# Reordering the gate's product, the squares and the activation step in a two-layer retention / latent-attention / MLP kernel

## The chip, the cores and the metric

The kernel runs on the 8 cores of one Trainium2 chip. Each core takes one element of the batch of 8 and all the weights, and the cores exchange nothing. The metric is the device time of the slowest core in microseconds (us).

## What is computed

Two layers over 2048 latent tokens and 256 context tokens of width 1024. The core of the reference:

```python
hx = modulate(rmsnorm(x, norm_mix[l]), sh1, sc1)
hc = modulate(rmsnorm(h, norm_mix[l]), csh1, csc1)
ox, oc = token_mix(hx, hc, w_in[l], ...)          # retention, latent attention, pooling, one output projection
x = x + g1 * ox
x = x + g2 * sq_relu_mlp(modulate(rmsnorm(x, norm_mlp[l]), sh2, sc2), w_ff1[l], w_ff2[l])
# inside token_mix, the retention branch: 4 heads of 64, chunks of 128 tokens, both directions
s = jnp.einsum('bnihd,bnjhd->bnhij', qc, kc) * d_in
o = jnp.einsum('bnhij,bnjhe->bnihe', s, vc) + jnp.einsum('bnihd,hi,bnhde->bnihe', qc, w_q, s_start)
ret = jax.nn.silu(g) * head_norm(o)               # g: the gate's product, hx @ w_in[:, 768:1024]
def sq_relu_mlp(h, w1, w2): return jnp.square(jax.nn.relu(h @ w1)) @ w2
```

The six modulation vectors of a layer come from silu(c) @ w_ada[l], a matrix of 1024 x 6144. The context stream stops after the first layer's MLP.

## The kernel before

**Layout.** Channels lie on partitions and tokens along the free axis. The residual stream X (float32) and its normed copy H (bf16) stay in SBUF for the whole run. The 2304 tokens are cut into five blocks: block 0 is the 256 context tokens, blocks 1 to 4 have 512 tokens each. Products go to eight PSUM banks of 128x512 float32 (psS is six of them, psO and psT one each), and a bank is written again only when its reader has released it.

**Order.** There is no scheduler. Three planners, mix_plan, attention_plan and mlp_plan, write lists of steps; the programs of the five engines walk the same list, each doing its own share of each step, and wait on semaphores. So the list is the order of the work on every engine at once, and an engine that stands at a step waits there although a later one is ready. The function merge interleaves several lists evenly by position. The steps that matter here:

- G (b, i): the i-th quarter of the squares of block b, on ACT (sqn from X). E (b): on PE the sum of the squares over channels (eight matmuls, psS from sqn and ones), then on ACT two operations that make rsn, the reciprocal root. P (b, c): on DVE X times scale times rsn (tmp or tmpn), then on ACT the shift into H, eight of them for a block. There are two tmp buffers and a single sqn buffer.
- f1 (it, f): eight matmuls W x H of job it, then relu on ACT (rl, two buffers), then the square on DVE (h, two sets). f2 (it, oc): four matmuls W x h, then on DVE the update of X. A job is one of 8 slices of the 4096 hidden channels with one block. There are 40 jobs in the first layer and 32 in the second. Iteration it holds f1 of job it and f2 of job it-1; block norms lie beside the first and the last iterations.
- T and W: transposes of the last attention block into psT with their copy to mixA, and its output projection, at the head of the MLP.
- A (j): one twelfth of the second layer's modulation, on PE with a 1 MB weight tile wadaB (two buffers), in the first layer's MLP. POOL issues its load, and POOL's list also holds the loads of the MLP's weights.
- In the retention loop, for a block b with nxt the next one: S, four groups of score products from qT and kT, each followed on DVE by a mask product (SD); q and qs, the next block's queries and their rotation (rawq, t, qT); g, the gate's product from H and Wg; og, on ACT three operations on eg and on DVE one product; o, the outputs; var, their variance, and mr, on DVE four products that make mixR; w, eight products of mixR with WoutR and their updates of X; K, eight small products that make attention keys, copied by ACT.

The order of the loop for a middle block is S, K 0 and 1, w 0 and 1, og, o, w 2 and 3, q and var and the rest of w, qs, mr, g of the next block with K 2 and 3 between, K 4 to 7, and S of the next block.

Of the kernel before, what the change touches and what calls it, by code (L numbers as in the profile page):

```python
# [13 lines left out]
T = 2304  # L14
# [64 lines left out]
def mix_plan(l, qblocks):  # L79
# [15 lines left out]
    for b in range(5):  # L95
        main = [("k", b, 0), ("k", b, 1)] + ([("ks", b, 0), ("ks", b, 1)] if b else [])
        if b == 4:
            main.append(("L", "lk"))
        main += [("vu", b, tb) for tb in tiles_of(b)]
        if l == 0:  # L100
            nrm = ([("E", b + 1, "mix")] + norm_parts(b + 1, "mix") if b < 4 else []) + ([("G", b + 2, i, "mix") for i in range(4)] if b < 3 else [])
        elif b == 0:
            nrm = [("E", 3, "mix")] + norm_parts(3, "mix")
        elif b == 1:
            nrm = [("G", 4, i, "mix") for i in range(4)] + [("E", 4, "mix")]
        else:
            nrm = norm_parts(4, "mix") if b == 2 else []
        out += merge(main, states(b - 1) if b else [], nrm)
        if l == 0 and b in (1, 2):
            out.append(("A", 3 + b))  # L110
# [36 lines left out]
    out += queries(qblocks[0]) + [("g", qblocks[0], 0), ("g", qblocks[0], 1)]  # L147
    for i, b in enumerate(qblocks):
        nxt = qblocks[i + 1] if i + 1 < nq else None
        w = [("w", qblocks[i - 1], oc) for oc in range(8)] if i else []  # L150
        out += [("S", b, cp, par) for cp in range(len(tiles_of(b)) // 2) for par in range(2)] + keys(b, 0, 1) + w[0:2]
        out += [("og", b, 0), ("og", b, 1), ("o", b, 0), ("o", b, 1)] + w[2:4]
        if nxt:
            out += [("q", nxt, 0)] + w[4:5] + [("var", b, 0), ("var", b, 1)] + w[5:6] + [("q", nxt, 1)] + w[6:8]
            out += [("qs", nxt, 0), ("qs", nxt, 1), ("mr", b, 0), ("mr", b, 1), ("g", nxt, 0)] + keys(b, 2, 3) + [("g", nxt, 1)] + keys(b, 4, 5, 6, 7)
        else:
            V = [("Vt", kt) for kt in range(NT)]
            out += [("L", "uq"), ("L", "outm")] + V[0:2] + [("var", b, 0), ("var", b, 1)] + w[4:8] + V[2:6]
            out += [("mr", b, 0), ("mr", b, 1)] + keys(b, 2, 3, 4) + V[6:8] + keys(b, 5, 6, 7)
            out += [("w", b, oc) for oc in range(8)] + V[8:]  # L160
# [60 lines left out]
def mlp_plan(blocks, final):  # L221
# [7 lines left out]
    steps = merge([("T", last, 0), ("T", last, 1)] + [("W", last, oc) for oc in range(6)], norm_parts(blocks[0], "mlp"))  # L229
    ada = [] if final else [("A", j) for j in range(12)]  # L230
    for it in range(len(jobs) + (0 if final else 1)):
# [27 lines left out]
        if 0 <= done and (final or done < 3):  # L259
            steps.append(("E", blocks[done], nm))  # L260
# [18 lines left out]
def build_nc():  # L279
# [236 lines left out]
    def pe_program(e, s):  # L516
# [226 lines left out]
        def transposes(l, bi, half):  # L743
            nq = BLK[bi][1] // 128
# [7 lines left out]
            rel[7] = [("dve", ("T", l, bi, half))]  # L752

        def projection(l, bi, oc, b):
# [4 lines left out]
            if oc == 0:  # L759
                e.wait_ge(*s.at("dve", ("T", l, bi, 1)))  # L760
# [116 lines left out]
    def act_program(e, s):  # L877
# [171 lines left out]
        for l in range(2):  # L1049
# [20 lines left out]
            for st in steps:  # L1070
                if st[0] in ("P", "G", "E"):
# [19 lines left out]
    def dve_program(e, s):  # L1091
# [217 lines left out]
        for l in range(2):  # L1309
# [37 lines left out]
            jobs, steps = MPLAN[l]  # L1347
            for st in steps:
                if st[0] == "T":
                    channels(l, st[1], st[2])  # L1350
                elif st[0] == "W":
# [12 lines left out]
                elif st[0] == "f1":  # L1364
                    _, it, f, b = st
                    n = BLK[jobs[it][1]][1]
                    if f == 0 and it >= 2:
                        e.wait_ge(*s.at("pe", ("f2", l, it - 2, 7)))
# [403 lines left out]
```

## Time and profile before

| | |
|---|---|
| median of 3 runs | 2377.03 us (2373.45 to 2482.9) |
| the profiled execution, its own time | 2379.07 us |
| its span, slowest core (core 5) | 2377.5 us; the eight cores 2364.7 to 2377.5 |
| PE busy | 2013.1 us, 85% of the span |
| DVE busy | 1197.9 us, 50% |
| ACT busy | 1111.5 us, 47% |
| POOL busy | 187.8 us, 8% |
| mean granted clock | 0.946 |

PE stands for TensorE's matmuls, DVE for VectorE, ACT for ScalarE, POOL for GpSimd. The profile follows core 5. In its time the first mix runs to about 383 us, the first attention to 684, the first MLP to 1304, the second mix to 1567, the second attention to 1856 and the second MLP to the end. Where an engine idled, a bracket behind the instruction says how long, and which engine and tile released it.

### The profile page before, as it was taken

To read this page: it belongs to the slowest core of one execution; us is meant where nothing else is said; L and a number is where in the kernel's file an instruction comes from. 1 tells how busy PE (TensorE), PEld (TensorE's weight loads), DVE (VectorE), ACT (ScalarE), POOL (GpSimd) and SP (SyncE) were. 2 spreads that over 40 slices of the span, in tenths; PEclk is the share of its full clock that TensorE was granted. 3 is DMA by queue.
4 is the path that set the end of the run, shared out by engine and by line. 5 is a ranking of instruction groups with operands and counts; after the bars stand their busy time and mean duration, and the time that the engine had idled before them with its cause. 6 is when DMAs were issued, how large, how long until landed. Compare 5 with 4: busy or idle time off the path is not lost.

```text
span 2377.5 us, 41130 instructions; the slowest of 8 cores (2364.7 to 2377.5 us)
## 1 busy us (share of the span) xinstructions
PE 2013.1 (85%) x14778; PEld 999.3 (42%) x14778; DVE 1197.9 (50%) x2032; ACT 1111.5 (47%) x1370; POOL 187.8 (8%) x243
## 2 busy tenths in 40 slices
PE   0678778999966999998996887789999779999996
PEld 0234333555533455554552333335555334444442
DVE  1455656222334666664665655642223456666657
ACT  2534346999874211112125433579998531111123
POOL 1012230000000000000000032300000000000000
PEclk9888989999987999998997998999999989999998
DMA  9523103420060443344100041120001412232004
GB/s 187 144 38 66 36 10 65 73 37 2 2 107 5 74 64 59 57 71 72 18 10 1 28 85 37 25 50 2 2 2 19 72 18 36 37 50 39 1 1 142
DMA packets 85953, 109.42 MB, mean 46 GB/s; under 512 B 8128, under 2 KB 62912, under 8 KB 85504
## 3 DMA queue, kind: packets, MB, share of 16 engines
q0 software_dynamic: 67968, 71.05, 19.9%
q1 hardware_dynamic: 17792, 35.75, 4.7%
q8 instruction: 127, 2.08, 0.4%
q14 instruction: 66, 0.54, 0.1%
HBM read 169.18 MB, written 8.39 MB: 75 GB/s over the span
## 4 chain that ended last, share of the span: by engine, by line
PE 69%; ACT 10%; DVE 9%; issue 7%; DMA 5%; POOL 1%; DVEq 0%; ACTq 0%; POOLq 0%; SPq 0%
PE psS L524 51%; PE psO L524 7%; ACT PT L884 6%; PE psT L524 6%; PE psO L804 4%; ACT sqn L884 2%; DVE X L468 2%; DMA wadaA<-w_ada 1%; DVE tmpn L1122 1%; DVE tmp L1122 1%; DMA rope<-ropeP 1%; DMA X<-xT 1%; DMA wadaB<-w_ada 1%; DVE psS L1093 1%; PE psS L699 0%
## 5 line engine op out<-in xcount | busy, mean ns | idle before, releaser
L884 ACT ACTIVATE PT<-psS 128x1536 bf16<-128x1536 f32 (+1 forms) x392 | 532.6, 1480 | 50.8 <-PE psS L524 47.6
L524 PE MATMUL psS<-H,W 128*128 128x512 bf16 (+1 forms) x1968 | 424.9, 372 | 14.4 <-ACT H L884 13.0
L524 PE MATMUL psS<-h,W 128*128 128x512 bf16 (+1 forms) x1976 | 430.8, 369 | 2.6 <-ACT rl L884 1.3
L468 DVE SCALAR_TENSOR_TENSOR X<-psS,modT,X 128x512 f32<-128x512 f32 (+1 forms) x573 | 400.9, 718 | 47.5 <-PE psS L524 21.1
L884 ACT ACTIVATE rl<-psS 128x512 f32<-128x512 f32 (+1 forms) x246 | 140.6, 572 | 589.8 <-PE psS L524 585.1
L1093 DVE TENSOR_TENSOR h<-rl 128x512 bf16<-128x512 f32 (+1 forms) x288 | 190.5, 663 | 371.5 <-ACT rl L884 371.5
L524 PE MATMUL psS<-qTh,kTm 128*128 128x512 bf16 (+1 forms) x1168 | 315.5, 378 | 29.3 <-ACT PT L884 22.7
L524 PEld LDWEIGHTS psS<-H,W 128*128 128x128 bf16 x1968 | 194.3, 99 | 231.0 <-issue 28.9
L524 PEld LDWEIGHTS psS<-h,W 128*128 128x128 bf16 x1976 | 193.7, 98 | 214.1 <-issue 6.5
L804 PEld LDWEIGHTS psO<-vaug,PT 128*128 128x128 bf16 x4640 | 188.7, 97 | 116.2 <-issue 45.4
L804 PE MATMUL psO<-vaug,PT 128*128 128x65 bf16 x4640 | 205.2, 193 | 18.4 <-DVE otok L1093 13.1
L1093 DVE TENSOR_TENSOR qTh<-psT,ropeQ 128x512 bf16<-128x512 f32 (+1 forms) x72 | 47.7, 662 | 267.1 <-PE psT L524 266.9
L524 PEld LDWEIGHTS psS<-qTh,kTm 128*128 128x128 bf16 x1168 | 88.0, 97 | 94.4 <-issue 48.0
L524 PE MATMUL psS<-sqn,ones 128*128 128x512 bf16 (+1 forms) x120 | 43.7, 533 | 90.8 <-ACT sqn L884 90.8
L468 DVE SCALAR_TENSOR_TENSOR X<-psT,modT,X 128x512 f32<-128x512 f32 (+1 forms) x92 | 65.6, 714 | 73.2 <-PE psT L524 71.5
L468 DVE SCALAR_TENSOR_TENSOR X<-psO,modT,X 128x512 f32<-128x512 f32 (+1 forms) x127 | 91.0, 717 | 13.0 <-PE psO L524 8.9
L884 ACT ACTIVATE H<-tmp,modT 128x512 bf16<-128x512 f32 (+1 forms) x72 | 49.9, 698 | 72.2 <-DVE tmp L1122 72.2
L524 PE MATMUL psO<-h,W 128*128 128x512 bf16 (+1 forms) x328 | 80.8, 369 | 0.7 <-DVE X L468 0.7
L884 ACT ACTIVATE H<-tmpn,modT 128x512 bf16<-128x512 f32 (+1 forms) x80 | 53.6, 678 | 59.4 <-DVE tmpn L1122 54.4
L1508 POOL DMA_DIRECT2D W<-w_ff x16 | 14.1, 881 | 844.8 <-DVE qTh L1093 421.7
L884 ACT ACTIVATE sqn<-X 128x1024 bf16<-128x1024 f32 (+1 forms) x76 | 72.0, 1000 | 15.1 <-DMA X<-xT 11.5
L524 PE MATMUL psO<-H,W 128*128 128x512 bf16 (+1 forms) x336 | 75.3, 367 | 0.0
(276 smaller groups left out, 1936.8 us busy)
## 6 DMA issues: line engine op xcount, KB each, us to landing
W<-w_ff POOLq DMA_DIRECT2D x32, 1024.0 KB, 8.8
wadaB<-w_ada POOLq DMA_DIRECT2D x12, 1024.0 KB, 14.3
X<-xT SPq DMA_DIRECT2D x4, 2048.0 KB, 16.4
rope<-ropeR SPq DMA_DIRECT2D x16, 512.0 KB, 3.6
outT<-ost SPq DMA_DIRECT2D x32, 256.0 KB, 2.5
wadaC<-w_ada POOLq DMA_DIRECT2D x6, 1024.0 KB, 8.3
wadaA<-w_ada POOLq DMA_DIRECT2D x4, 1024.0 KB, 25.1
rope<-ropeP SPq DMA_DIRECT2D x8, 512.0 KB, 3.8
```

The source lines that it names most:

```text
L468: return e.scalar_tensor_tensor(out=X[:, oc, t0:t0 + n], in0=src, scalar=mod(l, gvi, oc, 1 if bi == 0 else 0), in1=X[:, oc, t0:t0 + n], op ...
L524: return e.matmul(out, lhsT, rhs, start=start, stop=stop)
L804: o = e.matmul(psO[:, qt * 65:(qt + 1) * 65], PT[c % 3][:, j, qt * 128:(qt + 1) * 128], vaug[:, kt, h, :], start=first and qt == 0 and j = ...
L884: return e.activation(out=out, in_=in_, func=func, **kw)
L1093: return e.tensor_tensor(out=out, in0=a, in1=b, op=op)
L1122: e.scalar_tensor_tensor(out=tmp[c % 2][:, 0:n], in0=X[:, c, t0:t0 + n], scalar=A[:, l, c, w:w + 1], in1=rsn[bi % 2][:, 0:n], op0=ALU.mult ...
L1508: e.dma_start(out=W1[g % 3][:, :, :], in_=w1[:, :, g * 512:(g + 1) * 512]).then_inc(*s.up("W1%d" % (g % 3), (l, g), 16))
```

## The change

Five edits to the planners and what follows from them:

1. Retention loop. The gate's product g of a block moves from ahead of its scores to behind them, and w 0 to 3 spread around the two halves of g. K 0 to 5 of a block now stand right behind the next block's qs, ahead of the scores, and K 6 and 7 behind the scores.
2. MLP edges. The squares G of a block stand ahead of the norm parts P of another block in the same iteration, both at the head and at the tail of the MLP, and also in the second mix, where block 3's sum E now lies at the end of the first MLP, its parts one block later, and block 4's squares one block earlier.
3. DVE's square of relu (h) is issued one f1 step later; the fourth one of a job stands behind the first two updates of the previous job's f2.
4. The copies of psT at the head of both MLPs are done by ACT instead of DVE, all transposes come first, then block norms' parts, then W.
5. The steps A start two iterations later: A j lies in iteration 8+2j instead of 6+2j.

In the first layer's mix nothing but edit 1 applies. The core of the diff:

```diff
 # mix_plan, second layer's norms
         elif b == 0:
-            nrm = [("E", 3, "mix")] + norm_parts(3, "mix")
-        elif b == 1:
-            nrm = [("G", 4, i, "mix") for i in range(4)] + [("E", 4, "mix")]
+            nrm = [("G", 4, i, "mix") for i in range(4)]
         else:
-            nrm = norm_parts(4, "mix") if b == 2 else []
+            nrm = norm_parts(b + 2, "mix") if b < 3 else []
         out += merge(main, states(b - 1) if b else [], nrm)
+        if l == 1 and b == 1:
+            out.append(("E", 4, "mix"))
 # mix_plan, retention loop
-            out += [("qs", nxt, 0), ("qs", nxt, 1), ("mr", b, 0), ("mr", b, 1), ("g", nxt, 0)] + keys(b, 2, 3) + [("g", nxt, 1)] + keys(b, 4, 5, 6, 7)
+            out += [("qs", nxt, 0), ("qs", nxt, 1), ("mr", b, 0), ("mr", b, 1)] + keys(b, 0, 1, 2, 3, 4, 5)
...
+        out += [("g", b, 0)] + w[0:2] + [("g", b, 1), ("og", b, 0)] + w[2:4] + [("og", b, 1), ("o", b, 0), ("o", b, 1)]
 # mlp_plan
-    steps = merge([("T", last, 0), ("T", last, 1)] + [("W", last, oc) for oc in range(6)], norm_parts(blocks[0], "mlp"))
+    steps = [("T", last, 0), ("T", last, 1)] + norm_parts(blocks[0], "mlp") + [("W", last, oc) for oc in range(6)]
+        if it + 2 < nb:
+            other += [("G", blocks[it + 2], i, "mlp") for i in range(4)]
         if it + 1 < nb:
             other += norm_parts(blocks[it + 1], "mlp")
-        if it + 2 < nb:
-            other += [("G", blocks[it + 2], i, "mlp") for i in range(4)]
-        if it >= nb and it % 2 == 0 and ada:
+        if it >= nb + 2 and it % 2 == 0 and ada:
             other.append(ada.pop(0))
...
+        if done >= 0:
+            other += [("G", blocks[done], i, nm) for i in range(4)]
         if done >= 1:
             other += [("F", blocks[done - 1], c) for c in range(8)] if final else norm_parts(blocks[done - 1], nm)
-        if done >= 0:
-            other += [("G", blocks[done], i, nm) for i in range(4)]
...
-        if 0 <= done and (final or done < 3):
+        if 0 <= done:
             steps.append(("E", blocks[done], nm))
 # dve_program, MLP
                 elif st[0] == "f1":
-                    e.wait_ge(*s.at("act", ("rl", l, it, f)))
-                    tt(h1[it % 2][:, f, 0:n], rl[f % 2][:, 0:n], rl[f % 2][:, 0:n], ALU.mult).then_inc(*s.up("dve", ("h1", l, it, f)))
+                    if pending:
+                        activated(l, jobs, *pending)
+                    pending = st[1:3]
                 elif st[0] == "f2":
+                    if pending and (pending[0] == it or pending[1] == 3 and oc >= 2):
+                        activated(l, jobs, *pending)
+                        pending = None
```

How it moves the instructions, at three places. First ACT in the first iteration of the first MLP, before. H from tmp are shifts (of block 0 where they are 256 wide, else of block 1), rl the relus of block 0's job, sqn the squares of block 2, rsn its roots.

```order
L884 ACTIVATE H_44<-tmp20_157,modT_52 128x512
L884 ACTIVATE rl0_155<-psS0 128x256
L884 ACTIVATE H_44<-tmp21_158,modT_52 128x512
L884 ACTIVATE H_44<-tmp20_157,modT_52 128x512
L884 ACTIVATE rl1_156<-psS0 128x256
L884 ACTIVATE H_44<-tmp21_158,modT_52 128x512
L884 ACTIVATE sqn_168<-X_43 128x1024
L884 ACTIVATE rl0_155<-psS1 128x256
L884 ACTIVATE sqn_168<-X_43 128x1024 x2
L884 ACTIVATE rl1_156<-psS1 128x256
L884 ACTIVATE sqn_168<-X_43 128x1024
L884 ACTIVATE rsn0_170<-psS1,epsb_67 128x512
```

The same place after:

```order
L885 ACTIVATE H_44<-tmp20_157,modT_52 128x256
L885 ACTIVATE H_44<-tmp21_158,modT_52 128x256
L885 ACTIVATE sqn_168<-X_43 128x1024 x4
L885 ACTIVATE H_44<-tmp20_157,modT_52 128x512
L885 ACTIVATE rl0_155<-psS0 128x256
L885 ACTIVATE H_44<-tmp21_158,modT_52 128x512
L885 ACTIVATE H_44<-tmp20_157,modT_52 128x512
L885 ACTIVATE rl1_156<-psS0 128x256
L885 ACTIVATE H_44<-tmp21_158,modT_52 128x512
```

Block 2's four squares stood behind the eighth 512-token shift and among the relus; now they stand ahead of the first of these shifts.

Next DVE in the second iteration of the same MLP (job 1 of block 1, updates of job 0), before. h are squares of relu, tmp the scaled parts of block 2, X the updates.

```order
L1093 TENSOR_TENSOR h11_154<-rl0_155 128x512
L1122 SCALAR_TENSOR_TENSOR tmp20_157<-X_43,A2_57,rsn0_170 128x512
L1093 TENSOR_TENSOR h11_154<-rl1_156 128x512
L1122 SCALAR_TENSOR_TENSOR tmp21_158<-X_43,A2_57,rsn0_170 128x512
L1093 TENSOR_TENSOR h11_154<-rl0_155 128x512
L1122 SCALAR_TENSOR_TENSOR tmp20_157<-X_43,A2_57,rsn0_170 128x512
L1093 TENSOR_TENSOR h11_154<-rl1_156 128x512
L1122 SCALAR_TENSOR_TENSOR tmp21_158<-X_43,A2_57,rsn0_170 128x512
L468 SCALAR_TENSOR_TENSOR X_43<-psS1,modT_52,X_43 128x256
```

The same place after:

```order
L1101 TENSOR_TENSOR h11_154<-rl0_155 128x512
L1101 TENSOR_TENSOR h11_154<-rl1_156 128x512
L1101 TENSOR_TENSOR h11_154<-rl0_155 128x512
L468 SCALAR_TENSOR_TENSOR X_43<-psS1,modT_52,X_43 128x256
L1130 SCALAR_TENSOR_TENSOR tmp20_157<-X_43,A2_57,rsn0_170 128x512
L468 SCALAR_TENSOR_TENSOR X_43<-psS1,modT_52,X_43 128x256
L1130 SCALAR_TENSOR_TENSOR tmp21_158<-X_43,A2_57,rsn0_170 128x512
L1101 TENSOR_TENSOR h11_154<-rl1_156 128x512
L468 SCALAR_TENSOR_TENSOR X_43<-psS1,modT_52,X_43 128x256
L1130 SCALAR_TENSOR_TENSOR tmp20_157<-X_43,A2_57,rsn0_170 128x512
```

The parts of block 2 left the squares of relu and stand now between the updates, and the fourth square stands behind two updates.

Last PE in the retention loop, from the rotation of block 2's queries to the gate, before. qT x kT are scores, ckvn x Wukv the keys K.

```order
L524 MATMUL psT<-rawq0_115,perm_47 128x512
L524 MATMUL psS1<-rawq1_116,perm_47 128x512
L524 MATMUL psS0<-H_44,Wg_87 128x512 x8
L524 MATMUL psS1<-ckvn_144,Wukv_146 64x512
L524 MATMUL psO<-ckvn_144,Wukv_146 64x512
L524 MATMUL psS0<-H_44,Wg_87 128x512 x8
L524 MATMUL psT<-ckvn_144,Wukv_146 64x512
L524 MATMUL psS1<-ckvn_144,Wukv_146 64x512 x2
L524 MATMUL psO<-ckvn_144,Wukv_146 64x512
L524 MATMUL psT<-qT0_107,kT_74 128x128 x4
```

The same place after:

```order
L524 MATMUL psS1<-rawq0_115,perm_47 128x512
L524 MATMUL psO<-rawq1_116,perm_47 128x512
L524 MATMUL psT<-ckvn_144,Wukv_146 64x512
L524 MATMUL psS1<-ckvn_144,Wukv_146 64x512 x2
L524 MATMUL psO<-ckvn_144,Wukv_146 64x512
L524 MATMUL psT<-ckvn_144,Wukv_146 64x512
L524 MATMUL psS1<-ckvn_144,Wukv_146 64x512
L524 MATMUL psS1<-qT0_107,kT_74 128x128 x4
L524 MATMUL psO<-qT0_107,kT_74 128x128 x4
L524 MATMUL psT<-qT0_107,kT_74 128x128 x4
```

Both halves of the gate's product (Wg) stood ahead of the scores; they are now out of this piece, the nearer one four rows behind its end, and the keys take their place.

## Rows read from the trace of the kernel before

**Rows 1.** The page, part 2: TensorE clock in 40 slices of 59.4 us.

```profile
PEclk9888989999987999998997998999999989999998
```

**Rows 2.** Waits of PE, whole span: us in total, times, longest.

```profile
PE psS L524 <- ACT sqn L884: 90.8, 10, 18.5
PE psS L524 <- DVE eg L1093: 30.0, 7, 4.5
```

**Rows 3.** Chain that ended last, then PE timeline: start, us, what, [idle before].

```profile
1072.23 16.56 DMA wadaB<-w_ada
...
1089.03 0.99 PE L524 MATMUL psS<-silc,wadaB 128*128 128x2 bf16 x32 [10.31 <-DMA wadaB<-w_ada]
1089.88 2.72 PE L524 MATMUL psS<-h,W 128*128 128x256 bf16 x12
```

**Rows 4.** PE timeline, start of first MLP.

```profile
698.83 3.65 PE L524 MATMUL psS<-H,W 128*128 128x256 bf16 x32 [0.95 <-DVE tmp L1122]
...
713.25 3.57 PE L524 MATMUL psS<-sqn,ones 128*128 128x512 bf16 x8 [10.77 <-ACT sqn L884]
...
718.43 5.34 PE L524 MATMUL psS<-H,W 128*128 128x512 bf16 x24
...
738.09 3.57 PE L524 MATMUL psS<-sqn,ones 128*128 128x512 bf16 x8 [7.93 <-ACT sqn L884]
...
765.21 3.24 PE L524 MATMUL psS<-sqn,ones 128*128 128x512 bf16 x8 [8.30 <-ACT sqn L884]
...
787.43 9.24 PE L524 MATMUL psS<-H,W 128*128 128x512 bf16 x32 [5.17 <-ACT H L884]
```

**Rows 5.** DVE and ACT timelines, same stretch, block 3.

```profile
759.61 0.74 DVE L1122 SCALAR_TENSOR_TENSOR tmp<-X,A,rsn 128x512 f32<-128x512 f32 x1
760.27 0.75 DVE L468 SCALAR_TENSOR_TENSOR X<-psO,modT,X 128x512 f32<-128x512 f32 x1
...
760.45 0.72 ACT L884 ACTIVATE H<-tmp,modT 128x512 bf16<-128x512 f32 x1 [0.60 <-DVE tmp L1122]
761.08 3.88 ACT L884 ACTIVATE sqn<-X 128x1024 bf16<-128x1024 f32 x4
```

**Rows 6.** PE timeline, end of first MLP into second mix.

```profile
1255.37 3.57 PE L524 MATMUL psS<-sqn,ones 128*128 128x512 bf16 x8 [5.49 <-ACT sqn L884]
...
1282.21 3.57 PE L524 MATMUL psS<-sqn,ones 128*128 128x512 bf16 x8 [8.30 <-ACT sqn L884]
...
1301.06 3.26 PE L524 MATMUL psS<-sqn,ones 128*128 128x512 bf16 x8 [7.80 <-ACT sqn L884]
...
1324.24 1.90 PE L524 MATMUL psS<-sqn,ones 128*128 128x512 bf16 x8
```

**Rows 7.** PE timeline, start of second MLP.

```profile
1871.82 7.07 PE L524 MATMUL psS<-H,W 128*128 128x512 bf16 x32 [2.69 <-ACT H L884]
...
1887.38 3.57 PE L524 MATMUL psS<-sqn,ones 128*128 128x512 bf16 x8 [8.49 <-ACT sqn L884]
...
1913.31 3.57 PE L524 MATMUL psS<-sqn,ones 128*128 128x512 bf16 x8 [8.30 <-ACT sqn L884]
...
1936.61 8.07 PE L524 MATMUL psS<-H,W 128*128 128x512 bf16 x24 [5.17 <-ACT H L884]
```

**Rows 8.** PE and DVE timelines, one block of the retention loop.

```profile
294.61 3.57 PE L524 MATMUL psS<-H,Wg 128*128 128x512 bf16 x8 [4.01 <-DVE eg L1093]
...
296.16 0.69 DVE L1093 TENSOR_TENSOR mixR<-psS,eg 128x512 bf16<-128x512 f32 x1
...
306.44 0.41 PE L691 MATMUL psS<-SD,vu 128*64 128x128 bf16 x8
...
309.13 1.89 PE L524 MATMUL psS<-H,Wq 128*128 128x512 bf16 x8
...
320.90 3.52 PE L524 MATMUL psS<-H,Wg 128*128 128x512 bf16 x8 [4.54 <-DVE eg L1093]
```

**Rows 9.** DVE timeline, last queue of final norms.

```profile
2345.22 0.75 DVE L1384 SCALAR_TENSOR_TENSOR ost<-X,AFin,rsn 128x512 f32<-128x512 f32 x1 [0.24 <-ACT rsn L884]
```

More of the change, by code:

```diff
@@ L146, in mix_plan @@
     out += keys(0, *range(8)) if l == 1 else []
-    out += queries(qblocks[0]) + [("g", qblocks[0], 0), ("g", qblocks[0], 1)]
+    out += queries(qblocks[0])
     for i, b in enumerate(qblocks):
[L149 to L152, printed above, removed]
+        prev, nxt = qblocks[i - 1] if i else None, qblocks[i + 1] if i + 1 < nq else None
+        w = [("w", prev, oc) for oc in range(8)] if i else []
+        out += [("S", b, cp, par) for cp in range(len(tiles_of(b)) // 2) for par in range(2)] + (keys(prev, 6, 7) if i else [])
+        out += [("g", b, 0)] + w[0:2] + [("g", b, 1), ("og", b, 0)] + w[2:4] + [("og", b, 1), ("o", b, 0), ("o", b, 1)]
         if nxt:
             out += [("q", nxt, 0)] + w[4:5] + [("var", b, 0), ("var", b, 1)] + w[5:6] + [("q", nxt, 1)] + w[6:8]
-            out += [("qs", nxt, 0), ("qs", nxt, 1), ("mr", b, 0), ("mr", b, 1), ("g", nxt, 0)] + keys(b, 2, 3) + [("g", nxt, 1)] + keys(b, 4, 5, 6, 7)
+            out += [("qs", nxt, 0), ("qs", nxt, 1), ("mr", b, 0), ("mr", b, 1)] + keys(b, 0, 1, 2, 3, 4, 5)
         else:
@@ L158, in mix_plan @@
             out += [("L", "uq"), ("L", "outm")] + V[0:2] + [("var", b, 0), ("var", b, 1)] + w[4:8] + V[2:6]
-            out += [("mr", b, 0), ("mr", b, 1)] + keys(b, 2, 3, 4) + V[6:8] + keys(b, 5, 6, 7)
+            out += [("mr", b, 0), ("mr", b, 1)] + keys(b, 0, 1, 2, 3, 4) + V[6:8] + keys(b, 5, 6, 7)
             out += [("w", b, oc) for oc in range(8)] + V[8:]
@@ L743, in transposes @@
         def transposes(l, bi, half):
+            copier = "act" if bi == 4 else "dve"
             nq = BLK[bi][1] // 128
@@ L751, in transposes @@
             o.then_inc(*s.up("pe", ("T", l, bi, half)))
-            rel[7] = [("dve", ("T", l, bi, half))]
+            rel[7] = [(copier, ("T", l, bi, half))]
         def projection(l, bi, oc, b):
@@ L759, in projection @@
             if oc == 0:
-                e.wait_ge(*s.at("dve", ("T", l, bi, 1)))
+                e.wait_ge(*s.at("act" if bi == 4 else "dve", ("T", l, bi, 1)))
             for p in range(4):
@@ L1070, in act_program @@
             for st in steps:
+                if st[0] == "T":
+                    _, bi, half = st
+                    n = BLK[bi][1]
+                    if half == 0:
+                        e.wait_ge(*s.at("pe", ("W", l, bi - 1, 7)))
+                    e.wait_ge(*s.at("pe", ("T", l, bi, half)))
+                    act(mixA[:, 2 * half:2 * half + 2, 0:n], psT[:, 0:2 * n].rearrange("p (a i) -> p a i", a=2), AF.Copy).then_inc(*s.up("act", ("T", l, bi, half)))
                 if st[0] in ("P", "G", "E"):
@@ L1168, in attended, with activated @@
             xup(e, l, 2, oc, bi, bank(b, 0, 128, 0, BLK[bi][1])).then_inc(*s.up("dve", ("W", l, bi, oc)))
+        def activated(l, jobs, it, f):
+            n = BLK[jobs[it][1]][1]
+            if f == 0 and it >= 2:
+                e.wait_ge(*s.at("pe", ("f2", l, it - 2, 7)))
+            e.wait_ge(*s.at("act", ("rl", l, it, f)))
+            tt(h1[it % 2][:, f, 0:n], rl[f % 2][:, 0:n], rl[f % 2][:, 0:n], ALU.mult).then_inc(*s.up("dve", ("h1", l, it, f)))
         def squares(l, bi, i):
@@ L1347, in dve_program @@
             jobs, steps = MPLAN[l]
+            pending = None
             for st in steps:
[L1349 to L1351 removed]
+                if st[0] == "W":
                     attended(l, st[1], st[2], st[3])
@@ L1364, in dve_program @@
                 elif st[0] == "f1":
[L1365 to L1368, printed above, removed]
-                    e.wait_ge(*s.at("act", ("rl", l, it, f)))
-                    tt(h1[it % 2][:, f, 0:n], rl[f % 2][:, 0:n], rl[f % 2][:, 0:n], ALU.mult).then_inc(*s.up("dve", ("h1", l, it, f)))
+                    if pending:
+                        activated(l, jobs, *pending)
+                    pending = st[1:3]
                 elif st[0] == "f2":
                     _, it, oc, b = st
+                    if pending and (pending[0] == it or pending[1] == 3 and oc >= 2):
+                        activated(l, jobs, *pending)
+                        pending = None
                     e.wait_ge(*s.at("pe", ("f2", l, it, oc)))
```

## The prediction

> **What bounds the kernel now.** I read the page first. PE is busy 85% of the span, DVE and ACT about half, so PE is the engine to follow, and what can be won is its idle time and the time it runs at the lower of its two clock levels, 1.2 instead of 2.4 GHz. The slices of granted clock [rows 1] show where both lie: at 10 (printed 9) in the attentions and the middle of the MLPs, at 7 to 8 where stages meet. The list of PE's waits names the causes [rows 2]: 90.8 us in ten waits for squares on ACT (two of these, early in the first mix, are not touched), and 30.0 us in seven waits, one per block of the retention loop that has a next one, for DVE's product on eg. Then I went into these places with timelines. In steady state PE does 24 matmuls of 512 columns in 5.34 us, 0.22 us each [rows 4], so eight (one f1, one g half, one q, one E) take 1.73 us at 2.4 GHz and 3.57 at 1.2. Four (one f2) take 0.87.
>
> **The load for A (edit 5).** PE stands 10.31 us at one A, because its weight tile was issued only at 1072.23 and took 16.56 us to land. After it PE runs at half clock: 12 matmuls of 256 columns take 2.72 us where 1.3 would do, and as much again is lost on the rest of that f2 [rows 3]. POOL issues this tile once PE has passed iteration 25's f2 and the A two before it, and PE wants it in iteration 26. After the change PE wants it in iteration 28, two iterations of about 13 us later, against 16.56 us of transfer. The tile after it is issued at A 9, in iteration 26, and wanted in 30. POOL's queue behind these waits holds only weights wanted in iteration 35. So the wait goes, and nothing is late next. Gain 10.3 + 3 = 13 us, bounds 10 and 14.
> The Trainium skill (DMA: Bandwidth & Descriptors, section Anatomy of one DMA, SWDGE path) fits a transfer issued by GpSimd as 2.0 us plus bytes over 436 GB/s, an estimate of 4.4 us for this 1 MB tile. By that, PE would never have waited here, and the term would be nothing and the sum 13 us smaller. The trace has 16.56 us [rows 3], and the measurement decides.
>
> **Start of the first MLP (edits 2, 3, 4).** Before, each iteration ends with E, and E waits for squares that ACT reaches only behind eight shifts; PE stands 10.77, 7.93 and 8.30 us, restarts at half clock, and stands 5.17 us for block 4's shifts [rows 4]. From f1 of block 0 at 698.83 to f1 of block 4 at 787.43 it is 88.6 us. After, iteration by iteration. First: ACT takes the four squares (3.88 us, [rows 5]) while PE does W, so E follows f1 of block 0 at about 702 and ends at 705.5 at half clock; block 1's eight shifts at 0.66 to 0.72 and four relus end near 706.5, and f1 of block 1 starts at 707 instead of 716.6. Second: f1 takes 6.9, with the squares beside it; then DVE alternates update and part, 0.66 us a step [rows 5]; with a 256-column update (0.42) a pair is 1.08, eight pairs and the late square 9.3, and the last shift 0.7, so f1 of block 2 starts at about 724. Third: f1 with its first product at half clock 8.5, pairs of 1.32, so 0.6 + 10.6 + 0.7: block 3 at about 745. Fourth, no squares: 13.8 us of products, 1.7 of clock, about 1 for the last shift: block 4 at about 762, against 787.43. Gain 25 us. The wait that takes the squares' place is the one for the shifts, 3 to 5 us an iteration; that is in the sum. The bounds are 14 (each iteration loses 4 us more) and 31 (no clock lost, DVE keeps up).
> Edit 4 puts two copies of 128x1024 on ACT. No row shows this copy there; the nearest is a quarter of the squares, 0.97 us [rows 5], so 2 us if DVE's cost nothing, below nothing if it frees DVE for block 0's parts. I take 0.5 us, since W starts later but f1 of block 0 no longer waits for its parts.
> Edit 3 takes away nothing by itself: DVE no longer stands at a relu that has not come while parts are queued behind it. In the steady iterations the fourth square moves behind two updates, and f2 that needs it comes six f2 and four f1 later, 6 x 0.87 + 4 x 1.73 = 12 us. Cost nothing.
>
> **End of the first MLP and head of the second mix (edit 2).** The three sums there start at 1255.37, 1282.21 and 1301.06, after waits of 5.49, 8.30 and 7.80 us, and block 4's at 1324.24 in the mix [rows 6]. After, the first starts when f2 ends, 1249.8. An iteration is then 1.7 for E and 13.8 of products, and DVE's 0.6 x 4 + 1.32 x 8 = 13 fits under it: the second at 1265.3. The third waits: DVE ends block 2's updates at about 1270, ACT does two roots and four squares (5.2), so it starts at 1276 and ends at 1279.5. The mix starts then, at 1279.5 instead of 1304.2. Its first two blocks took 20 us up to block 4's sum; they now carry block 3's parts beside the rotation of k and the states on DVE, about 13 us of work in block 1's stretch, and I give them 22.5. Block 4's sum at 1302 against 1324.24: gain 22, I take 21; bounds 12 and 26.
>
> **Start of the second MLP (edits 2, 3, 4).** The same with four blocks of 512 [rows 7]. f1 of block 1 starts at 1870 instead of 1871.82; the squares are done beside W, E follows at 1877, f1 of block 2 at 1879 (before 1890.7); then 6.9 + 0.6 + 10.6 + 0.7 gives 1898 (1916.7), and 8.6 + 6.9 + 1 gives 1914.5 against 1936.61. Gain 22; bounds 12 and 24.
>
> **Retention loop (edit 1).** Before, PE stands 4.01 us ahead of g, since g's bank is released by mr's first product on DVE, and g's first half then runs at half clock, 3.57 us. From g at 294.61 it is 14.5 to the next q at 309.13 and 26.3 to the next g [rows 8]. After, PE does keys and scores in this gap, but the mask products wait behind mr on DVE, which ends at 296.85. K 6 and 7 need the banks of the first two scores, so two masks, 1.3 us: g can start at 298.6. Then g, two w, g, two w: 1.73 or 3.57, 0.87, 1.73, 0.87, and o (2.69 less two w, 1.8): q at 305.6, or 307.5 with half clock, against 309.13. That is 1.7 to 3.5 us for each of seven passages; I take 2.4, 17 us. Bounds 0 and 25. Behind the g that now waits stand only w and o, and POOL's qd is unchanged.
>
> **Tail.** In the last MLP, block 1's eight output products move behind block 2's squares, between updates; DVE then reaches block 2's first output, at 2345.22 before [rows 9], about 2 us later, and the end follows. Cost 2, bounds 0 and 4.
>
> **Sum.** 13 + 25 + 21 + 22 + 17 - 2 = 96 us, against the profiled execution's own 2379.07 (span 2377.5); its own time lies 2 us above the median of the runs. So 2283 us. All bounds together give 44 to 120, 2259 to 2335.
>
> **Rivals.** (a) The edges gain only half. DVE and ACT have as much to do there as before, about 1.32 us a pair, and the waits for squares come back as waits for shifts. For it: 5.17 us of just this wait stand in the rows of both MLPs, where no squares were left. Then 68 become 34: 2379 - 62 = 2317. (b) That, and the loop's gain is eaten by its new order (K 6 and 7, g and ACT's three operations in series): about 2340, within 2%. (c) PE's small waits in the new loop keep it at half clock all through a block. It has about 17 us of work at 2.4 GHz per block, so 33 instead of a period of 26.3: seven times 7 is 49 lost in place of 17 won, 2349. Against it, the clock is back within 4 us after every wait in the rows. The Trainium skill (TensorE: Matmul & The Clock Gate, section A second HAM failure mode: psum-queue depth-cycling) tells of a kernel that went in and out of half clock through brief idling between bank cycles, as this one would. (d) Slower: the fourth square reaches f2 too late in every one of the 72 steady iterations. If it cost one product, 1.73 us, that is 125 us, less the 96: 2408. It decides from 1.3 us an iteration; the 12 us of slack above speak against it. (e) The change doesn't do what it says in one place; that is inside (a).
>
> **Numbers.** Forecast 0.65, (a) 0.20, (b) 0.07, (c) 0.03, (d) 0.02, above all bounds 0.03. The range leaves out (b), (c), (d), the worse half of (a) and little below: 2260 to 2320. A measurement of this kernel tells about 2%, 47.5 us, from no change: faster beyond that 0.65 + 0.20 + 0.03 = 0.88, within 0.10, slower 0.02.
>
> **What would show it.** In the profile after, no wait for wadaB; PE's waits for squares down from 90.8 to under 45 us and waits for H, at the edges, up to 25 to 35; from f1 of block 0 to f1 of block 4 about 64 us; the second mix starting about 70 us earlier (the first loop, the first MLP's start, the load for A and its end); periods of the loop near 24 us with the wait for eg gone and one for SD in its place. The forecast is wrong if E still stands behind ACT's shifts, if g starts later than 4 us after its old place, or if the clock's low stretches grow.

## The result and the profile after

The changed kernel took 2293.34 us (median of 4 runs, 2289.88 to 2297.64). Against the kernel before, run beside it on the same chip, the ratio is 0.9656, interval 0.9625 to 0.9688: 82 us less, 74 to 89. The forecast was 96 less, a time of 2283. Some executions of the kernel before and of the variants below had one die at a lower clock; they are left out of every ratio here.

The page and the list of PE's waits of the changed kernel (us in total, times, longest) answer to [rows 1, 2].

```profile
PEclk9888979999998999999999998899999899999998
```

```profile
PE psS L524 <- ACT sqn L885: 26.0, 3, 16.3
PE psS L524 <- ACT H L885: 24.1, 7, 5.5
...
PE psO L524 <- ACT sqn L885: 16.6, 3, 7.8
...
PE psS L524 <- DVE qT L1101: 10.5, 10, 1.3
...
PE psS L524 <- DVE SD L1101: 6.5, 7, 1.0
...
PE psO L524 <- ACT H L885: 3.4, 1, 3.4
```

The waits for squares on psS fell from 90.8 to 26.0 us, of which 23.2 are two early ones that the change doesn't touch (those on psO, 16.6, are two more of these and 4.7 us near the end); the wait for eg and the one for wadaB are gone. What replaced them: H, 27.5 together, of which the six waits at the MLPs' starts make 25.7, and SD and qT in the loop. The start of the first MLP on PE, for [rows 4]:

```profile
688.19 3.66 PE L524 MATMUL psS<-H,W 128*128 128x256 bf16 x32
691.68 1.89 PE L524 MATMUL psS<-sqn,ones 128*128 128x512 bf16 x8
696.95 2.69 PE L524 MATMUL psO<-H,W 128*128 128x512 bf16 x8 [3.38 <-ACT H L885]
...
709.03 1.89 PE L524 MATMUL psS<-sqn,ones 128*128 128x512 bf16 x8
716.43 3.57 PE L524 MATMUL psS<-H,W 128*128 128x512 bf16 x8 [5.51 <-ACT H L885]
...
725.96 3.62 PE L524 MATMUL psS<-h,W 128*128 128x512 bf16 x16
...
732.87 1.89 PE L524 MATMUL psS<-sqn,ones 128*128 128x512 bf16 x8
739.41 5.00 PE L524 MATMUL psS<-H,W 128*128 128x512 bf16 x16 [4.66 <-ACT H L885]
...
747.70 4.48 PE L524 MATMUL psS<-h,W 128*128 128x512 bf16 x20
...
758.51 8.75 PE L524 MATMUL psS<-H,W 128*128 128x512 bf16 x32 [3.74 <-ACT H L885]
```

The sums now follow at once and at 2.4 GHz. Each next f1 waits instead for the last shift, and its first products run at half clock: up to 3.57 us for eight where 1.89 is full clock. DVE in the second of these iterations, and its first update in the third:

```profile
700.43 0.69 DVE L1101 TENSOR_TENSOR h<-rl 128x512 bf16<-128x512 f32 x1 [3.94 <-ACT rl L885]
703.04 0.69 DVE L1101 TENSOR_TENSOR h<-rl 128x512 bf16<-128x512 f32 x1 [1.91 <-ACT rl L885]
704.77 0.69 DVE L1101 TENSOR_TENSOR h<-rl 128x512 bf16<-128x512 f32 x1 [1.03 <-ACT rl L885]
706.24 0.48 DVE L468 SCALAR_TENSOR_TENSOR X<-psS,modT,X 128x256 f32<-128x256 f32 x1 [0.78 <-PE psS L524]
706.64 0.74 DVE L1130 SCALAR_TENSOR_TENSOR tmp<-X,A,rsn 128x512 f32<-128x512 f32 x1
...
727.09 0.75 DVE L468 SCALAR_TENSOR_TENSOR X<-psS,modT,X 128x512 f32<-128x512 f32 x1 [1.21 <-PE psS L524]
```

It idles beside f1 (3.94, 1.91, 1.03 us) and does the parts only afterwards, between the updates. The end of the first MLP, for [rows 6]; the second MLP, for [rows 7]; and the loop, for [rows 8]:

```profile
1192.28 1.04 PE L524 MATMUL psS<-sqn,ones 128*128 128x256 bf16 x8
...
1206.96 1.89 PE L524 MATMUL psS<-sqn,ones 128*128 128x512 bf16 x8
...
1222.50 1.89 PE L524 MATMUL psS<-sqn,ones 128*128 128x512 bf16 x8
1234.20 3.35 PE L524 MATMUL psS<-sqn,ones 128*128 128x512 bf16 x8 [2.73 <-ACT sqn L885]
1239.53 1.03 PE L524 MATMUL psS<-H,Wk 128*128 128x256 bf16 x8 [1.98 <-DVE X L468]
...
1259.72 1.89 PE L524 MATMUL psS<-sqn,ones 128*128 128x512 bf16 x8
...
1797.72 7.07 PE L524 MATMUL psS<-H,W 128*128 128x512 bf16 x32
1804.63 1.89 PE L524 MATMUL psS<-sqn,ones 128*128 128x512 bf16 x8
1807.28 1.89 PE L524 MATMUL psO<-H,W 128*128 128x512 bf16 x8 [0.76 <-DVE h L1101]
```

```profile
294.29 3.59 PE L524 MATMUL psS<-H,Wg 128*128 128x512 bf16 x8
...
303.47 1.90 PE L524 MATMUL psT<-H,Wq 128*128 128x512 bf16 x8
...
312.93 0.61 PE L524 MATMUL psS<-ckvn,Wukv 128*64 128x512 bf16 x1 [1.02 <-DVE qT L1101]
...
318.11 0.60 PE L524 MATMUL psS<-ckvn,Wukv 128*64 128x512 bf16 x1 [0.80 <-DVE SD L1101]
```

In the loop q now comes 9.2 us after g, not 14.5, and g in turn 15.1 us after the q ahead of it, not 10.9; the keys wait for banks (qT, SD), and g's first half still runs at half clock. In the first layer's loop the granted clock stood at half for 32.4 us on the median core (27.3 before), in the second layer's for 27.3 (27.3): what the loop gains is waiting, and no clock. In the starts of the MLPs the time at half clock fell from 37.5 to 17.1 and from 23.9 to 6.8 us.

Where the time went, by stages. For each stage I took the start of its first product from the PE timeline of every core in the profiled execution, and the median of the eight lengths (they lie within 2 us of each other in most rows, within 6 in those with waits for transfers):

| stage, first product to first product | before | after | change | forecast |
|---|---|---|---|---|
| loop, first layer (Wq to Wuq) | 128.3 | 119.4 | -8.9 | -9.6 |
| attention to W of the first MLP | 305.6 | 306.8 | +1.3 | +0.5 |
| W to f1 of job 0 | 10.0 | 9.6 | -0.4 | 0 |
| f1 of job 0 to f1 of job 5 | 104.4 | 85.8 | -18.6 | -25.5 |
| job 5 to block 0's sum at the end | 430.4 | 418.3 | -12.1 | -13 |
| that to block 4's sum in the second mix | 89.1 | 67.5 | -21.6 | -21 |
| that to the second layer's Wq | 127.3 | 125.9 | -1.4 | 0 |
| loop, second layer | 115.3 | 106.9 | -8.4 | -7.2 |
| second attention, W, to f1 | 305.6 | 302.8 | -2.8 | with the next |
| f1 of job 0 to block 1's final sum | 453.8 | 437.8 | -16.0 | -22 |
| that to PE's last product | 35.0 | 38.2 | +3.2 | +2 |

The changes add to 85.7 us, inside the ratio's interval. The second mix starts 65 us earlier on the profiled core (about 70 forecast), and from f1 of block 0 to f1 of block 4 in the first MLP it is 70.3 us (about 64 forecast). The two starts of MLPs miss: 17.7 where 25 was forecast (with the copies), and 18.8 for 22.

### The profile page after: what moved, and what is told of

Same layout as the page of the kernel before. It is cut to its first block, busy times and chain, and to the rows that moved or that the text cites. A ratio compares the mean times of both kernels' runs of the same rounds, so it can differ in the third digit from the quotient of the medians.

```text
span 2288.3 us, 41130 instructions; the slowest of 8 cores (2280.6 to 2288.3 us)
## 1 busy us (share of the span) xinstructions
PE 2005.4 (88%) x14778; PEld 1002.2 (44%) x14778; DVE 1191.6 (52%) x2028; ACT 1117.4 (49%) x1374; POOL 188.5 (8%) x243
## 4 chain that ended last, share of the span: by engine, by line
PE 73%; ACT 9%; DVE 7%; issue 6%; DMA 4%; POOL 0%; DVEq 0%; ACTq 0%; POOLq 0%; SPq 0%
PE psS L524 53%; PE psO L524 8%; PE psT L524 6%; ACT PT L885 6%; PE psO L805 4%; DVE X L468 2%; DMA wadaA<-w_ada 2%; DVE tmpn L1130 1%; ACT sqn L885 1%; DMA WpTf<-wpoolT 1%; ACT H L885 1%; DVE tmp L1130 1%; DMA X<-xT 1%; DVE psS L1101 1%; PE psT L527 1%
## 5 line engine op out<-in xcount | busy, mean ns | idle before, releaser
L468 DVE SCALAR_TENSOR_TENSOR X<-psS,modT,X 128x512 f32<-128x512 f32 (+1 forms) x581 | 406.6, 718 | 105.8 <-PE psS L524 85.7
L805 PE MATMUL psO<-vaug,PT 128*128 128x65 bf16 x4640 | 205.2, 194 | 17.3 <-DVE otok L1101 12.3
L468 DVE SCALAR_TENSOR_TENSOR X<-psO,modT,X 128x512 f32<-128x512 f32 (+1 forms) x117 | 83.9, 717 | 28.6 <-PE psO L524 25.2
L885 ACT ACTIVATE rl<-psO 128x512 f32<-128x512 f32 (+1 forms) x42 | 24.0, 572 | 96.2 <-PE psO L524 96.2
```

What stands on the lines that cost most here:

```text
L468: return e.scalar_tensor_tensor(out=X[:, oc, t0:t0 + n], in0=src, scalar=mod(l, gvi, oc, 1 if bi == 0 else 0), in1=X[:, oc, t0:t0 + n], op ...
L805: o = e.matmul(psO[:, qt * 65:(qt + 1) * 65], PT[c % 3][:, j, qt * 128:(qt + 1) * 128], vaug[:, kt, h, :], start=first and qt == 0 and j = ...
L885: return e.activation(out=out, in_=in_, func=func, **kw)
```

## The experiments

Eleven kernels ran, each against the kernel before on the same chip. A ratio has an interval of 0.0015 to 0.0024 each way, 3.5 to 6 us, and that of the changed kernel 0.0031, so a difference from the changed kernel taken from the ratios is open by some 8 us. The stage lengths, taken in each as above from one execution, are the finer measure: stages that an edit does not touch and that hold no wait for a transfer repeat within about 1 us. Where less than 8 us is at stake below, it rests on them.

**The loop put back.** The loop of mix_plan as before, all else changed:

```diff
-    out += queries(qblocks[0])
+    out += queries(qblocks[0]) + [("g", qblocks[0], 0), ("g", qblocks[0], 1)]
...
-        out += [("g", b, 0)] + w[0:2] + [("g", b, 1), ("og", b, 0)] + w[2:4] + [("og", b, 1), ("o", b, 0), ("o", b, 1)]
...
+        out += [("og", b, 0), ("og", b, 1), ("o", b, 0), ("o", b, 1)] + w[2:4]
...
-            out += [("qs", nxt, 0), ("qs", nxt, 1), ("mr", b, 0), ("mr", b, 1)] + keys(b, 0, 1, 2, 3, 4, 5)
+            out += [("qs", nxt, 0), ("qs", nxt, 1), ("mr", b, 0), ("mr", b, 1), ("g", nxt, 0)] + keys(b, 2, 3) + [("g", nxt, 1)] + keys(b, 4, 5, 6, 7)
```

> The changed kernel with only the retention loop put back (gate's product ahead of the scores, keys 2 to 7 around it). My theory, from the two traces: the loop is worth 11.7 us in layer 1 (first attention begins at 371.6 instead of 383.3) and 7.9 in layer 2, so this kernel takes 19 to 20 us more than the changed one, about 2310, with the waits for eg back (seven of about 4.3 us). Rival: part of the 7.9 us in layer 2 comes from the second mix's moved norms and not from the loop; then 12 to 17 us more.

Ratio 0.9739 (0.9722 to 0.9755), median 2313.86. The loops take 127.1 and 115.1 us again, 7.8 and 8.2 more, and the wait is back:

```profile
PE psS L524 <- DVE eg L1101: 30.0, 7, 4.5
```

So the loop's edit is worth 16 us by the stages (20 by the ratios), in both layers alike; the second layer's part is the loop's, not that of the moved norms.

**The load steps put back.**

```diff
-        if it >= nb + 2 and it % 2 == 0 and ada:
+        if it >= nb and it % 2 == 0 and ada:
```

> The changed kernel with only the A steps back at iteration 6+2j. Theory: the wait of about 10 us for the load of wadaB and the half clock behind it return: 12 to 15 us slower, about 2307. Rival: the load only happened to be slow at that one place; with the MLP shifted in time against the other cores' transfers it lands earlier, and the kernel is slower by less than 5 us.

Ratio 0.9699 (0.9681 to 0.9716). Only the stage with the loads changes by more than 1.5 us, 418.3 to 428.3 us, and PE waits for the tile:

```profile
PE psS L524 <- DMA wadaB<-w_ada: 9.9, 1, 9.9
```

Edit 5 is worth 10 us here and 12 between the two kernels; this kernel's cores took 426.3 to 431.8 us in the stage, so the size of the wait varies from core to core.

**The copies put back on DVE,** in the new order of steps:

```diff
-            copier = "act" if bi == 4 else "dve"
+            copier = "dve"
...
```

> The changed kernel with only the copies of psT at the head of the MLPs back on DVE, in the new order of steps. My prediction priced the copy on ACT as a loss of 0.5 us. The trace shows PE waiting 1.26 us for each copy against 0.94 before, and DVE idle for 4.3 us ahead of block 0's parts because ACT's shifts stand behind the copies. Theory: 1 to 2 us faster per MLP, 2 to 4 in all, 2289. Rival: no difference, since block 1's parts end at the same time whoever copies (DVE then carries 1.1 us more).

Ratio 0.9671 (0.9650 to 0.9691): not told from the changed kernel by the ratio. By stages W and the first f1 come 4.1 us earlier in all, as expected (a copy takes 1.02 us on ACT, 0.69 on DVE), but the first MLP then loses 1.9 and the second 5.6: 3.4 us slower. The sign was wrong, and for the second MLP one row says most of why:

```profile
1815.07 3.48 PE L524 MATMUL psO<-H,W 128*128 128x512 bf16 x8 [2.93 <-DVE h L1094]
```

With ACT's copies PE idled 0.76 us there and kept 2.4 GHz (1807.28 above); here it reached the place earlier, idled 2.93 for the same square of relu, and came back at half clock.

**Edit 3 put back.**

```diff
-                    if pending:
-                        activated(l, jobs, *pending)
-                    pending = st[1:3]
+                    activated(l, jobs, *st[1:3])
```

> The changed kernel with only edit 3 put back (DVE squares a relu in its own f1 step). My prediction priced this edit at nothing: same time within 3 us, 2290 to 2296. Rival: with parts queued in DVE behind a relu that has not come (block 4's parts, which lie between the f1 steps of the fourth iteration), DVE starts them late and the two MLP starts lose 2 to 3 us each, and the steady iterations may lose where DVE waits: 5 us or more, about 2298.

Ratio 0.9721 (0.9700 to 0.9742): 15 us slower than the changed kernel, 17 by stages. The first MLP's start takes 92.5 us (85.8), the second MLP 448.2 (437.8); the middle and the ends are the same within 0.5. My prediction had priced this edit at nothing. Hence its counterpart:

**Edit 3 alone, on the kernel before.** The same lines the other way round.

> The kernel before with edit 3 alone. Theory: what edit 3 gives does not need the other edits: parts start earlier, so shifts and squares do, and the starts gain 10 to 16 us, about 2363. Rival, my prediction's view: nothing by itself, within 3 us of the kernel before, and it pays only once squares stand first.

Ratio 0.9875 (0.9856 to 0.9894), 30 us faster (25 to 35), more than the 10 to 16 expected. Stages: first start 91.7 (104.4), end 63.8 of 69.0 up to the mix, second MLP 446.2 (453.8), together 25.5. What it takes away stood in the trace of the kernel before, DVE and then ACT in the second iteration of the first MLP:

```profile
722.15 0.69 DVE L1093 TENSOR_TENSOR h<-rl 128x512 bf16<-128x512 f32 x1 [1.40 <-ACT rl L884]
722.76 0.75 DVE L1122 SCALAR_TENSOR_TENSOR tmp<-X,A,rsn 128x512 f32<-128x512 f32 x1
724.91 0.69 DVE L1093 TENSOR_TENSOR h<-rl 128x512 bf16<-128x512 f32 x1 [1.40 <-ACT rl L884]
```

```profile
720.84 0.72 ACT L884 ACTIVATE H<-tmp,modT 128x512 bf16<-128x512 f32 x1 [1.55 <-DVE tmp L1122]
721.47 0.58 ACT L884 ACTIVATE rl<-psS 128x512 f32<-128x512 f32 x1
723.60 0.72 ACT L884 ACTIVATE H<-tmp,modT 128x512 bf16<-128x512 f32 x1 [1.55 <-DVE tmp L1122]
```

The two engines work in turn: square, part, shift, relu, and the next square waits for that relu. A round takes 2.76 us, where PE makes the product of one f1 step in 1.73, and each engine idles half of it. With edit 3 alone the same place reads:

```profile
718.46 0.69 DVE L1093 TENSOR_TENSOR h<-rl 128x512 bf16<-128x512 f32 x1 [0.38 <-ACT rl L884]
719.06 0.75 DVE L1122 SCALAR_TENSOR_TENSOR tmp<-X,A,rsn 128x512 f32<-128x512 f32 x1
720.18 0.69 DVE L1093 TENSOR_TENSOR h<-rl 128x512 bf16<-128x512 f32 x1 [0.37 <-ACT rl L884]
```

Rounds of 1.72 us, PE's own pace. The ring is open, since the square is that of the relu one step back.

**Squares put back behind the parts, at the starts only.**

```diff
+        if it + 1 < nb:
+            other += norm_parts(blocks[it + 1], "mlp")
         if it + 2 < nb:
             other += [("G", blocks[it + 2], i, "mlp") for i in range(4)]
-        if it + 1 < nb:
-            other += norm_parts(blocks[it + 1], "mlp")
```

> The changed kernel with only the squares at the start of both MLPs back behind the parts. Theory: squares first is worth about 11 us in the first MLP and 6 in the second, the rest of the starts' gain being edit 3 (put back alone, it cost 6.4 and 9.6 us there): 15 to 20 us slower, about 2310. Rival: the two edits each suffice to take the wait away, and this one alone costs under 8 us.

Ratio 0.9703 (0.9688 to 0.9717), median 2307.78. First start 93.1 us (85.8), second MLP 445.6 (437.8): 7.3 and 7.8, 15 in all (11 by the ratios). With edit 3 put back instead it was 6.7 and 10.4: the starts need both.

**The same at the ends, and the second mix's norms as before.**

```diff
         elif b == 0:
-            nrm = [("G", 4, i, "mix") for i in range(4)]
+            nrm = [("E", 3, "mix")] + norm_parts(3, "mix")
...
+        if done >= 1:
+            other += [("F", blocks[done - 1], c) for c in range(8)] if final else norm_parts(blocks[done - 1], nm)
         if done >= 0:
             other += [("G", blocks[done], i, nm) for i in range(4)]
-        if done >= 1:
-            other += [("F", blocks[done - 1], c) for c in range(8)] if final else norm_parts(blocks[done - 1], nm)
...
-        if 0 <= done:
+        if 0 <= done and (final or done < 3):
```

> The changed kernel with edit 2 put back at the ends of both MLPs and in the second mix (parts ahead of squares there, block 3's sum back in the mix). Theory: the stage from block 0's sum to the second mix grows from 47.3 to 69.0 us with waits of 5.5, 8.3 and 7.8 us for squares, and the tail of the last MLP gets back about 3 of them: 18 to 20 us slower, about 2312. Rival: only half of it, since edit 3 alone lets DVE start the parts earlier: 10 us slower.

Ratio 0.9712 (0.9696 to 0.9729). From block 0's sum to the mix 64.0 us (47.3, and 69.0 before edit 3), and the tail 36.1 (38.2). The edit is worth 16 us at this end; the other 5 that I had given to it are edit 3's.

**Clock held through the waits.** PE fills the waits for H with products that go nowhere:

```diff
+                            fill = ({1: 15, 2: 25, 3: 21, 4: 17}, {2: 21, 3: 17})[l].get(it, 0)
+                            if fill:
+                                free(7)
+                            for _ in range(fill):
+                                mm(bank(7, 0, 128, 0, 512), ones[:, :], W1[0][:, 0, 0:512], True, True)
                             e.wait_ge(*s.at("act", ("H", ("mlp", l), bi, 7)))
```

> The changed kernel with idle products of 512 columns (ones times a weight tile, into a bank nobody reads) ahead of the f1 of blocks 1 to 4 in the first MLP (15, 25, 21 and 17 of them) and of blocks 3 and 4 in the second (21 and 17), as many as fill the waits for shifts of 3.4 to 5.5 us at 0.216 us each. It adds work that no result uses. Theory: the starts fell short of my forecast because PE restarts at half clock after each of these waits, 2 to 3 us each, and DVE's updates wait for the later end of f1: with the clock held, 10 to 14 us faster, about 2281. Rival: DVE's pairs of update and part alone set the pace; then under 4 us, or slower.

Ratio 0.9607 (0.9593 to 0.9622), median 2284.75. The first start takes 78.5 us (85.8), the second MLP 434.4 (437.8): 10.7 us in all (12 by the ratios), inside the 10 to 14 expected. In the trace the fill runs to the start of f1, and f1 at full clock; from the start of f2 to the next f1 it is as long as without the fill (723.42 to 736.88, 13.46 us; 725.96 to 739.41 above, 13.45):

```profile
710.84 5.56 PE L524 MATMUL psT<-W,ones 128*128 128x512 bf16 x25
716.52 1.89 PE L524 MATMUL psS<-H,W 128*128 128x512 bf16 x8
...
723.42 3.62 PE L524 MATMUL psS<-h,W 128*128 128x512 bf16 x16
...
736.88 3.61 PE L524 MATMUL psS<-H,W 128*128 128x512 bf16 x16
```

So this kernel shows what the half clock costs; that it was why my forecast fell short, as I expected, does not follow from it (see below).

**Parts dense beside f1.**

```diff
-        if it + 2 < nb:
-            other += [("G", blocks[it + 2], i, "mlp") for i in range(4)]
-        if it + 1 < nb:
-            other += norm_parts(blocks[it + 1], "mlp")
...
-        steps += merge(main, other)
+        if it + 1 < nb:
+            sq = [("G", blocks[it + 2], i, "mlp") for i in range(4)] if it + 2 < nb else []
+            if it:
+                steps += merge(main[:4], norm_parts(blocks[it + 1], "mlp")) + merge(main[4:], sq)
+            else:
+                steps += sq + merge(main, norm_parts(blocks[it + 1], "mlp"))
+        else:
+            steps += merge(main, other)
```

> The changed kernel with the norms' steps at the starts of both MLPs placed otherwise: the eight parts of the next block all between the four f1 steps (where the trace shows DVE idle for 5.4, 2.0 and 1.0 us), the squares between the f2 steps, in the first iteration squares first as now. Theory: what is late is DVE, which does parts between updates while it idles beside f1; with the parts there, DVE and ACT need 13 us or less in an iteration of 15.5 us of products, the waits for shifts go, and f1 of block 0 to f1 of block 4 shrinks from 70.3 to about 52 us and the second MLP's start from 49.3 to about 39: 25 us faster, about 2267. Rival: ACT, with eight shifts and four relus inside f1 (7.7 us), delays the relus or the squares, and waits for squares return: less than 8 us, or slower.

Ratio 0.9525 (0.9509 to 0.9541), median 2264.56, 29 us less than the changed kernel (31 by the ratios). The first start takes 69.5 us (85.8), the second MLP 426.1 (437.8): 28 of it, where the theory had 25. The edit moves the squares too, beside f2; what each of the two moves is worth was not separated. Of the waits for H only the first of 3.2 us and one of 1.0 are left; one wait for squares of 1.99 us is new:

```profile
698.67 2.62 PE L527 MATMUL psO<-H,W 128*128 128x512 bf16 x8 [3.22 <-ACT H L888]
...
712.90 3.19 PE L527 MATMUL psS<-sqn,ones 128*128 128x512 bf16 x8 [1.99 <-ACT sqn L888]
...
730.24 1.89 PE L527 MATMUL psS<-sqn,ones 128*128 128x512 bf16 x8
```

**The same without edit 3.** To the dense parts comes the short diff of edit 3 put back, above.

> The kernel with the dense parts at the starts, with edit 3 put back (DVE squares a relu in its own f1 step). Theory: edit 3 is worth 16 us in the changed kernel because parts stand in DVE's queue behind relus that have not come; with the parts dense between the f1 steps even more of them stand there, so it costs 15 us or more here too, about 2280. Rival: the parts beside f1 end in time either way (their work is 7.7 us against 6.9 of products, and DVE then has the time of f2), and it costs under 5 us.

Ratio 0.9693 (0.9669 to 0.9716), 40 us over the dense parts with edit 3: their gain is gone. The starts grow by 24.3 and 17.9 us. The ring is back, now with two parts in a round of 3.42 us on DVE:

```profile
708.13 0.69 DVE L1104 TENSOR_TENSOR h<-rl 128x512 bf16<-128x512 f32 x1 [1.40 <-ACT rl L888]
708.74 1.41 DVE L1133 SCALAR_TENSOR_TENSOR tmp<-X,A,rsn 128x512 f32<-128x512 f32 x2
711.55 0.69 DVE L1104 TENSOR_TENSOR h<-rl 128x512 bf16<-128x512 f32 x1 [1.40 <-ACT rl L888]
```

**Dense parts, and the last MLP's outputs ahead of the squares again.**

```diff
-        if done >= 0:
+        if done >= 0 and not final:
             other += [("G", blocks[done], i, nm) for i in range(4)]
...
+        if done >= 0 and final:
+            other += [("G", blocks[done], i, nm) for i in range(4)]
```

> The kernel with the dense parts at the starts, and in the last MLP the final norm's outputs ahead of the squares as in the kernel before (the rest of edit 2 stays). The traces give the tail, from block 1's final sum to PE's last product, 35.0 us before and 38.2 after on all cores. Theory: 3 us faster than the kernel with dense parts, 2261 or so, and this stage back near 35. Rival: the stage stays at 38, as it grew for another reason (the later square of relu).

Ratio 0.9503 (0.9485 to 0.9522). By the ratio no difference from the dense parts (0.9525); the tail stage is 35.6 us on the median core, 2.6 less than 38.2. This version has the lowest ratio, 118 us under the kernel before and some 36 under the changed one.

## Why the prediction was right and where it was wrong

**Right in mechanism and size:** the load for A (13 forecast, 12 between the kernels, 10 when put back); the end of the first MLP with the second mix's head (21, measured 21.6, though 5 of these came by edit 3, see below); the loop (17, measured 17.3), with the eg wait gone, periods of 22.9, 25.0 and 24.4 us and small waits for SD. The tail cost 3.2 where I took 2. The sums did move to the end of f2, as I had put them.

**Wrong in size: the starts of the MLPs,** forecast 25 and 22 us, measured 17.7 and 18.8. This is the step that failed, and with it went 10 of the 96 us. The walk had each iteration as f1 and then what DVE and ACT still have to do until the next block's last shift. On the profiled core, with the forecast in us beside it:

| iteration | f1, forecast | f1, measured | start of f2 to the next f1, forecast | measured |
|---|---|---|---|---|
| first MLP, second | 6.9 | 8.6 | 10.0 | 10.9 |
| first MLP, third | 8.5 | 9.5 | 11.9 | 13.5 |
| first MLP, fourth | 8.6 | 8.3 | 7.9 | 10.8 |
| second MLP, second | 6.9 | 6.9 | 11.9 | 13.5 |
| second MLP, third | 8.6 | 8.6 | 7.9 | 10.8 |

From the first f1 to block 4's the walk came to 63.2 us in the first MLP and 44.5 in the second; it took 70.3 and 49.3. The larger error is in the second pair of columns, the work on DVE and ACT behind f1: 5.4 us too little in the first MLP and 4.5 in the second, where it is nearly all of the 4.8. In the third iteration I left out that the first update starts 1.13 us after f2's first product (727.09 against 725.96), and the last shift lands 1.1 us after the last part ends, not 0.7. In the fourth I let the last shift land 1 us behind f2's products; DVE still has updates and parts to do there, and PE waits 3.74 us, at 758.51. The smaller error is the clock, 2.4 us in the first MLP and nothing in the second: I had priced half clock in the third and fourth iterations only, and in the first MLP the f1 of the second, behind its wait for H, began at half clock too, and in the third it lasted longer.

Holding the clock gave back 7.3 and 3.4 us, about as much as the two misses, but that is chance: part of it was in the forecast already, 3.4 us in the first MLP and 1.7 in the second, and the stretches from f2 to the next f1 stayed as they were (10.9, 13.5, 10.8). Parts beside f1 shortened these to 8.6, 8.7 and 6.9 us. Rival (a) had the edges give 34 us; they gave 58 of the 68 forecast, though with 25.7 us of waits for shifts (25 to 35 forecast), and what it said of DVE and ACT, that they have as much to do there as before, is what my walk sized too low.

**Wrong: "Edit 3 takes away nothing by itself".** Alone on the kernel before it is worth 30 us by the ratio (25 by the stages), in the changed kernel 15 to 17, with dense parts 40: its worth depends on how many parts stand between the relus. The sum was not far off since the iterations were walked as DVE would run after it, and its gain stood in my terms under squares first. The ring of 2.76 us a step was in the trace of the kernel before; I read how long PE stood at the sums and not why ACT came to the squares so late. For the ends the same holds for 5 us of the 21.

**Wrong in sign, and small: the copies on ACT.** Costed at 0.5, worth 3.4 us by the stages and not resolved by the ratios; most of that is the 0.76 against 2.93 us of idling and the half clock behind it.

**The rivals.** (c), half clock all through a loop block, did not come: q ran 1.90 us for eight, behind a g at 3.59, and the clock stood at half for some 10 of the 25 us of that block. (d), a late fourth square, did not: the 430 us of steady iterations lost 12 us for the load and nothing was added; with edit 3 put back that stage is 417.9 against 418.3. By the fit of the Trainium skill (DMA: Bandwidth & Descriptors, section Anatomy of one DMA, SWDGE path), an estimate of 4.4 us for the tile, edit 5 would have been worth nothing. The trace does not agree: putting the edit back cost 10 us.

Open is what a steady clock in the loop would give. It falls ahead of the gate, not at it: in the block shown above the granted clock is 1.00 from 284 to 288 us, 0.55 from 288 to 291 and 0.50 from there to 298, and PE waited 1.44, 1.03 and 1.03 us with one to three single products between, from 284 to 289.4. No other order of these waits was tried.

## What to carry to other kernels

Where two engines serve each other through one ordered list, write down the ring (who waits for whose product of the same step) and its round time; if it exceeds PE's step, put one side a step behind, before any other reordering. Work that must be ready by the end of a stage belongs in the stretch where its engine idles, not spread evenly over the stage. A new wait is to be costed by the whole chain that ends it, here from f2's first product over every update and part to the last shift, and then with its restart at half clock.

## What the chip showed that I had not expected

PE kept 2.4 GHz over an idle time of 0.76 us at the second MLP's start (eight products in 1.89 us after it), and fell to half clock after 2.93 us at the same place (3.48 us), and also around a wait of 1.99 us in the first MLP of the dense kernel (3.19 us): two orders that differ by 2 us in one wait differ by more in time. Each such restart was worth about 1.8 us here, 10.7 us over six.
